# Differential attention with the merge of its two maps moved behind the product with the values

**Trace summary.** How to read it: one execution, slowest core, us unless ns; L and a number is a source line. 1 busy time by engine, 2 the same in 40 slices (tenths; PEclk the granted TensorE clock), 3 DMA queues, 4 the chain that set the end, 5 groups by cost and what they waited for, 6 DMA issues and landing times.

```text
span 2745.7 us, 48114 instructions; the slowest of 8 cores (2721.6 to 2745.7 us)
## 1 busy us (share of the span) xinstructions
PE 2189.0 (80%) x14026; PEld 1103.0 (40%) x14026; DVE 1509.2 (55%) x3082; ACT 1357.0 (49%) x2974; POOL 1137.6 (41%) x1922
## 2 busy tenths in 40 slices
PE   1588877767778979998758887777677798899998
PEld 0243434345445334443323444334444543344443
DVE  3267857857764642223553676676676557222255
ACT  2155656657776632223334565556677666122233
POOL 3035634465344015544550545365443520445343
PEclk9898988669789989999989888967787898999999
DMA  9514434369987965763952343434799798466344
GB/s 217 90 34 68 69 68 71 73 113 157 168 152 112 152 94 51 75 64 105 183 140 42 54 69 55 70 78 77 133 165 162 126 135 147 61 70 75 63 130 149
DMA packets 827576, 282.67 MB, mean 103 GB/s; under 512 B 782220, under 2 KB 811320, under 8 KB 826936
## 3 DMA queue, kind: packets, MB, share of 16 engines
q1 hardware_dynamic: 685072, 228.85, 42.1%
q0 software_dynamic: 140672, 49.16, 17.6%
q10 hardware_dynamic: 1576, 1.59, 0.2%
HBM read 137.81 MB, written 25.18 MB: 59 GB/s over the span
## 4 chain that ended last, share of the span: by engine, by line
PE 49%; DVE 11%; issue 10%; POOL 9%; DMA 8%; SPq 7%; ACT 5%; DVEq 1%; POOLq 0%; ACTq 0%
PE ps L543 12%; PE ps L550 6%; PE ps L617 5%; DMA arena<-arena 5%; SPq L1532 5%; PE ps L707 4%; DVE arena L1038 4%; PE ps L630 3%; DVE arena L1019 3%; PE ps L589 3%; PE ps L562 3%; POOL arena L1330 2%; PE ps L711 2%; PE ps L623 2%; PE ps L686 2%
## 5 line engine op out<-in xcount | busy, mean ns | idle before, releaser
L1019 DVE TENSOR_SCALAR_CACHE_REDUCE arena<-ps 128x1024 f32<-128x1024 f32 (+7 forms) x512 | 496.1, 989 | 265.4 <-PE ps L711 103.6
L707 PE MATMUL ps<-arena 96*128 96x512 bf16 (+7 forms) x1280 | 420.6, 405 | 201.1 <-DVE arena L1019 196.9
L858 ACT ACTIVATE arena<-arena 128x1152 f32<-128x1152 f32 (+15 forms) x256 | 306.2, 1201 | 152.3 <-DVE arena L1019 151.9
L543 PE MATMUL ps<-arena 128*128 128x512 bf16 x1536 | 366.5, 382 | 14.8 <-SPq L515 14.8
L864 ACT ACTIVATE arena<-arena 128x1152 bf16<-128x1152 f32 (+15 forms) x256 | 306.3, 1197 | 138.6 <-DMA arena<-arena 83.9
L1184 DVE SCALAR_TENSOR_TENSOR arena<-arena,ps 128x512 f32<-128x512 f32 x192 | 132.0, 687 | 385.3 <-ACT arena L922 385.3
L922 ACT ACTIVATE arena<-ps 128x512 f32<-128x512 f32 x192 | 114.7, 598 | 416.3 <-PE ps L550 416.3
L1019 DVE TENSOR_SCALAR_CACHE_REDUCE arena<-ps,arena 128x128 f32<-128x128 f32 (+7 forms) x256 | 208.6, 817 | 166.0 <-PE ps L714 85.0
L617 PE MATMUL ps<-arena 128*128 128x512 bf16 x832 | 210.8, 403 | 74.7 <-SPq L515 37.3
L1330 POOL TENSOR_TENSOR arena<-arena 128x512 f32<-128x512 f32 x96 | 127.6, 1330 | 335.4 <-ACT arena L805 335.2
L630 PE MATMUL ps<-arena 128*128 128x256 bf16 x1536 | 208.4, 296 | 48.8 <-DMA arena<-w_in 21.6
(11 more groups left out here) (185 smaller groups left out, 3832.3 us busy)
## 6 DMA issues: line engine op xcount, KB each, us to landing
arena<-w_in POOLq DMA_DIRECT2D x68, 256.0 KB, 7.0
arena<-x SPq DMA_DIRECT2D x32, 512.0 KB, 10.9
arena<-arena SPq DMA_TRANSPOSE x588, 3.6
x_scr<-arena SPq DMA_DIRECT2D x16, 512.0 KB, 3.3
arena<-x_scr SPq DMA_DIRECT2D x16, 512.0 KB, 4.4
out<-arena SPq DMA_DIRECT2D x16, 512.0 KB, 3.3
u_scr<-arena SPq DMA_DIRECT2D x14, 512.0 KB, 3.2
arena<-u_scr SPq DMA_DIRECT2D x14, 512.0 KB, 6.0
```

The costliest lines, as they stand in the source:

```text
L543: pe.matmul(PS(pg), WG[wb][:, kc, br, :], hT[:, kc, tb * 512:(tb + 1) * 512], start=kc == 0, stop=kc == 7)
L707: mm = pe.matmul(ps[:, 0:b - a], q, kr[hd % 2][p0:p0 + K, a:b], start=True, stop=True)
L858: ins = act.activation(out=buf[:, 0:N], in_=buf[:, 0:N], func=AF.Exp, scale=-1.0, bias=mn[:, 4 * (n % 4) + 2 * m + (last // 2):4 * (n % 4) ...
L1019: dve.tensor_scalar(out=buf[:, c0:c0 + w], in0=PSP((pair + 2 * p) % 4)[:, 0:w], scalar1=0.0, scalar2=start, op0=ALU.add, op1=ALU.min, accu ...
```

**Starting point.**

- time, median of 3 runs: 2752.1 us (2746.9 to 2849.8)
- profiled execution, its own time: 2747.1 us
- its span, slowest core: 2745.7 us (cores: 2721.6 to 2745.7)
- TensorE matmul busy: 2189.0 us, 80%
- VectorE busy: 1509.2 us, 55%
- ScalarE busy: 1357.0 us, 49%
- GpSimd busy: 1137.6 us, 41%
- granted TensorE clock, mean over the span: 0.879 of full speed

**Reference program.**

```python
s = jnp.einsum('bqhmd,bkhmd->bhmqk', qb, kf) * scale        # m: two maps a head
s = jnp.where(rel >= 0, s + bias[None, :, None], NEG)
pm = jax.nn.softmax(s, axis=-1)
w = pm[:, :, 0] - lam * pm[:, :, 1]
return jnp.einsum('bhqk,bkhe->bqhe', w.astype(v.dtype), v)  # v: 128 columns a head
...
oa = (rms_norm(oa, da_subln[l]) * (1.0 - lam_init)).reshape(B, S, DA_WIDTH)
```

**Modification.** Both maps go through the transposes and the product on their own. ScalarE writes each map's exponentials as bf16 straight into a buffer of its own, SyncE transposes both, TensorE multiplies both with the values into neighbouring 128-column slices of a bank (two jobs a bank, where there were four), and VectorE merges the two outputs of a pair of jobs from PSUM. ScalarE's squares for the norm read the merged rows from SBUF, and its copy out of PSUM is gone. The transposed maps need more places, so they are laid over buffers that are free at that time, with waits where those are taken over; some units are put elsewhere in the order, one group of them (`bv` 0) from the last head of stage a to the first of b.

```diff
-    ("a", 2): [("lat", t) for t in range(16)] + four("aq", 3) + four("ak", 3) + four("kv"),
-    ("a", 3): four("bq", 0) + four("bk", 0) + four("bv", 0),
-    ("b", 0): eight("bz", 0) + four("bq", 1) + four("bk", 1),
+    ("a", 2): four("aq", 3) + [("lat", t) for t in range(16)] + four("ak", 3) + four("kv"),
+    ("a", 3): four("bq", 0) + four("bk", 0),
+    ("b", 0): eight("bz", 0) + four("bv", 0) + four("bq", 1) + four("bk", 1),
...
         def product(n):
...
-                for j in range(i + 1):
-                    mm = pe.matmul(PS(bank)[:, (n % 4) * 128:(n % 4 + 1) * 128], pt[:, j, :],
-                                   v_all[hd // 2][:, j, (hd % 2) * 128:(hd % 2 + 1) * 128], start=j == 0, stop=j == i)
-                o_free[bank] = (s_O, (l, n // 4))
+                for m in range(2):
+                    if m == 1:
+                        pt = PTV(n, 1)
+                        pe.wait_ge(s_PT[pb_no(n, 1)].h, s_PT[pb_no(n, 1)].at(l, n, 1))
+                    k = 2 * (n % 2) + m
+                    for j in range(i + 1):
+                        mm = pe.matmul(PS(bank)[:, k * 128:(k + 1) * 128], pt[:, j, :],
+                                       v_all[hd // 2][:, j, (hd % 2) * 128:(hd % 2 + 1) * 128], start=j == 0, stop=j == i)
+                o_free[bank] = (s_O, (l, n // 2))
...
         def probs(n):
...
-                    ins = act.activation(out=buf[:, 0:N], in_=buf[:, 0:N], func=AF.Exp, scale=-1.0,
...
-                ins.then_inc(s_P.h, s_P.mark(l, n))
+                    wait_turned(act, l, n, m)
...
+                    act.activation(out=PBV(n, m)[:, 0:N], in_=SB[s_slots(n)[m]][:, 0:N], func=AF.Exp, scale=-1.0,
...
+                                   ).then_inc(s_P.h, s_P.mark(l, n, m))
...
         def minima(n):
...
-                    if st == "a" and n >= 2 and m == 0:
-                        dve.wait_ge(s_W.h, s_W.at(l, n - 2))
+                    if st == "a" and n >= 2:
+                        dve.wait_ge(s_P.h, s_P.at(l, n - 2, m))
...
         def merge(n):
...
-            dve.scalar_tensor_tensor(out=PB[slot4(n)][:, 0:N], in0=b[:, 0:N], scalar=c, in1=a[:, 0:N], op0=ALU.mult, op1=ALU.add
-                                     ).then_inc(s_W.h, s_W.mark(l, n))
+            o = Ocp[s // 8][:, s % 8 - 1:s % 8 + 1, :]
+            oo = PS(bank).rearrange("p (k m c) -> p k m c", m=2, c=128)
+            dve.tensor_copy(out=o, in_=oo[:, :, 0, :]).then_inc(s_nw.h, s_nw.mark())
...
+            for k in range(2):
+                ins = dve.scalar_tensor_tensor(out=o[:, k, :], in0=oo[:, k, 1, :], scalar=cc[:, c0 + 2 + k:c0 + 3 + k], in1=o[:, k, :],
+                                               op0=ALU.mult, op1=ALU.add)
+            ins.then_inc(s_O.h, s_O.mark(l, gi))
...
-            if 1 <= n <= NJ and JOBS[n - 1][0] == "a":
-                merge(n - 1)
+            for j in DUE.get(n - 2, []):
+                if JOBS[j][0] == "a" and j % 2 == 1:
+                    merge(j)
...
         def turn_probs(n):
...
+            for m in maps(n):
...
+                sp.dma_start_transpose(out=PTV(n, m), in_=PBV(n, m)[:, 0:pt_blocks(n) * 128]).then_inc(s_PT[k].h, s_PT[k].mark(l, n, m, by=16))
```

More of the change, by code:

```diff
@@ L113, in spread @@
             total = total * 0.9
-        if hk == ("b", 0):
-            total = total * 0.5
         done = 0
@@ L122, in spread @@
                 due = max(due, (4, 7, 9, 11, 13, 15, 16)[min(n, 6)])
+            if hk == ("b", 0):
+                k = n - NA
+                due = (1, 2, 4, 6, 9, 12, 14, 16, 17, 18, 19, 20)[min(k, 11)] if p == len(pieces(JOBS[n])) - 1 else done
             if (n, p) == slots[-1][:2]:
@@ L253, in emit @@
     s_P = sem("probs")
-    s_W = sem("probs_merged")
     s_PT = [sem("dma_probs_transposed_%d" % i) for i in range(4)]
     s_V = sem("pv_done")
-    s_O = sem("o_copied")
+    s_O = sem("o_merged")
     s_Od = sem("u_bc")
@@ L321, in emit @@
     rdB = f32(4)
-    d1 = f32(4)
+    d1 = f32(8)
     cc = f32(8)
@@ L368, in emit @@
     PB = [b16(2048), b16(2048), b16(1024), b16(1024)]
-    PT0 = [b16(16, 128), b16(16, 128), b16(8, 128), b16(8, 128)]
+    o_pt = top[0]
+    b16(6144)
     qr = [b16(S_), b16(S_)]
@@ L390, in emit @@
     krraw = f32(NT, 32)
-    PTX = [vb16(o_g, 16, 128), vb16(o_g + 4096, 8, 128)]
     bC = vb16(o_tr, 2, 8, 256)
@@ L401, in emit @@
     szC1 = vb16(o_l + 8192, NT, 256)
-    PTC = [vb16(o_l + 16384, 8, 128), vb16(o_l + 18432, 8, 128)]
     hnq = [b16(256), b16(256)]
@@ L440, in slot4, with maps, pb_no, PBV @@
         return (0, 2, 1, 3)[n % 4]
-    PT = PT0 + PTX + PTC
-    def pt_no(n):
+    def maps(n):
+        return (0, 1) if JOBS[n][0] == "a" else (0,)
+    def pb_no(n, m):
+        return 2 * m + n % 2 if JOBS[n][0] == "a" else n % 4
+    def PBV(n, m):
+        return PB[(0, 2, 1, 3)[pb_no(n, m)]]
+    def pt_off(n, m):
         st = JOBS[n][0]
         if st == "a":
-            return slot4(n)
-        if st == "b":
[L450 to L454, removed]
-    for n_ in range(NJ):
-        PTPREV[n_] = last_.get(pt_no(n_))
-        last_[pt_no(n_)] = n_
+            if n % 4 == 0:
+                return o_pt + 4096 * m
+            if n % 4 == 1:
+                return o_pt + 8192 + 2048 * m
+            if n % 4 == 2:
+                return (o_l + 4096 if n < 34 else o_v) + 4096 * m
+            return (o_l + 12288 if n < 47 else o_sz if n < 51 else o_g) + 2048 * m
+        if st == "b":
+            return ((o_pt, o_pt + 4096, o_g) if n % 2 == 0 else (o_pt + 8192, o_pt + 10240, o_g + 4096))[(n // 2 + 1) % 3]
+        return (o_pt, o_pt + 4096, o_pt + 8192, o_pt + 10240, o_l + 16384, o_l + 18432)[n % 6]
+    def pt_blocks(n):
+        return 8 if JOBS[n][0] == "c" else tile_of(JOBS[n][0], JOBS[n][2]) + 1
+    def PTV(n, m):
+        return vb16(pt_off(n, m), pt_blocks(n), 128)
+    PTPREV, PBPREV = {}, {}
+    used_, last_ = [], {}
+    for n_ in range(NJ):
+        for m_ in maps(n_):
+            a_ = pt_off(n_, m_)
+            b_ = a_ + pt_blocks(n_) * 256
+            over = [j for j, a, b in used_ if a < b_ and a_ < b]
+            PTPREV[(n_, m_)] = max(over) if over else None
+            used_.append((n_, a_, b_))
+            PBPREV[(n_, m_)] = last_.get(pb_no(n_, m_))
+            last_[pb_no(n_, m_)] = (n_, m_)
     def s_slots(n):
@@ L462, in s_slots, with wait_turned, o_bank @@
         return (slot4(n),)
-    def wait_turned(h, l, n):
-        if n >= 4:
-            h.wait_ge(s_PT[n % 4].h, s_PT[n % 4].at(l, n - 4))
+    def wait_turned(h, l, n, m):
+        if PBPREV[(n, m)] is not None:
+            k = pb_no(n, m)
+            h.wait_ge(s_PT[k].h, s_PT[k].at(l, *PBPREV[(n, m)]))
+    def o_bank(n):
+        return 4 + (n % 2 if JOBS[n][0] == "c" else (n // (2 if JOBS[n][0] == "a" else 4)) % 2)
     def gate_of(st, hd):
@@ L721, in product @@
             st, hd, s = JOBS[n]
-            bank = 4 + (n % 2 if st == "c" else (n // 4) % 2)
-            if bank in o_free and (st == "c" or n % 4 == 0):
+            bank = o_bank(n)
+            if bank in o_free and (st == "c" or n % (2 if st == "a" else 4) == 0):
                 fs, fk = o_free[bank]
                 pe.wait_ge(fs.h, fs.at(*fk))
-            pt = PT[pt_no(n)]
-            pe.wait_ge(s_PT[n % 4].h, s_PT[n % 4].at(l, n))
+            pt = PTV(n, 0)
+            pe.wait_ge(s_PT[pb_no(n, 0)].h, s_PT[pb_no(n, 0)].at(l, n, 0))
             if st == "a":
@@ L830, in finish @@
             elif kind == "bv":
+                if u == ("bv", 0, 0):
+                    act.wait_ge(s_V.h, s_V.at(l, NA - 1))
                 ins = act.activation(out=vB[u[1]][:, 4 * u[2]:4 * u[2] + 4, :], in_=PS(b).rearrange("p (t a) -> p t a", a=128), func=AF.Copy)
@@ L843, in probs @@
                 act.wait_ge(s_T.h, s_T.at(l, n, 0))
-                wait_turned(act, l, n)
+                wait_turned(act, l, n, 0)
                 src = PSP(PAIR[n]).rearrange("p (a b) -> p a b", b=256)
@@ L855, in probs @@
                     act.wait_ge(s_T.h, s_T.at(l, n, last - 1 + m))
-                    buf = SB[s_slots(n)[m]]
-                    dcol = d0[:, hd % 2, s:s + 1] if m == 0 else d1[:, n % 4:n % 4 + 1]
-                    ins = act.activation(out=buf[:, 0:N], in_=buf[:, 0:N], func=AF.Exp, scale=-1.0,
-                                         bias=mn[:, 4 * (n % 4) + 2 * m + (last // 2):4 * (n % 4) + 2 * m + (last // 2) + 1], accum_out=dcol)
-                ins.then_inc(s_P.h, s_P.mark(l, n))
+                    wait_turned(act, l, n, m)
@@ L861, in probs @@
+                    dcol = d0[:, hd % 2, s:s + 1] if m == 0 else d1[:, n % 8:n % 8 + 1]
+                    act.activation(out=PBV(n, m)[:, 0:N], in_=SB[s_slots(n)[m]][:, 0:N], func=AF.Exp, scale=-1.0,
+                                   bias=mn[:, 4 * (n % 4) + 2 * m + (last // 2):4 * (n % 4) + 2 * m + (last // 2) + 1], accum_out=dcol
+                                   ).then_inc(s_P.h, s_P.mark(l, n, m))
             else:
```

(70 more changed lines are left out.)

**Forecast.** The first mixer was taken to turn from VectorE's pace to TensorE's. Per layer, 52 us of products less 46 of waits (+6), less 19 for the clock, gave about -13, -26 in all: 2726 us, 8 times in 10 between 2660 and 2785.

**After the run.** New time over old: 0.9897, so faster.

The changed kernel takes 2726.1 us (median of 17 runs, 2713.0 to 2941.0); the kernel before, run beside it, 2835.6 us (17 runs, 2742.2 to 2955.5). Some executions of either kernel run with one die at a lower clock, and they carry these medians; the ratio of the undisturbed runs is **0.9897, 95% interval 0.9866 to 0.9929**, that is some 28 us of 2750, faster by 1.0%.

A forecast was written before the change was run, and what follows sets the result against it.

The forecast's parts named there:

- 544 more products a layer take 52 us and cannot hide, less 19 for the clock: 66 us in all: First mixer, TensorE: doing the product twice adds about 52 us a layer, unhidden at 80% busy; 19 us counted back for clock.
- Two thirds of TensorE's 69 us of waits a layer go, 92 us in all: First mixer: with VectorE's wide merge gone, 46 of the 69 us a layer that scores wait for VectorE's minima come back.
- The clock rises from 0.84 to 0.90: First mixer: a TensorE kept fed is granted 0.90, so 404 us of matmul work cost 377; 19 of 27 us counted.
- The doubled transposes should fit, for the DMA share is 0.36: First mixer, DMA: transposes double but should fit at a share of 0.36; no time was added for them.
- VectorE's new merge takes 1.9 us a pair, 61 us a layer: First mixer, VectorE: 32 merges of two 128-column outputs a layer, 61 us; VectorE falls from 304 to about 235 us.
- The strongest way to the other side: First mixer: clock stays 0.84, waits only move, products cost some 40 us a layer; about 2830 us; over 2% slower given 0.10.

**Why the prediction was right in sum and not in its terms.**

The main cause of the measured gain (ratio 0.9897, about 28 us) is that VectorE's wide merge no longer stands between the minima of one job and the next. With such a pass put back and all else as changed, stage a took 1010 us in place of 887, and TensorE's waits for the minima in the first layer went from 32.4 back to 69.5 us (69.0 in the kernel before). The forecast was 2726 us, 26 less than before, with that cause.

What TensorE did in stage a, from the first projection to the last product with the values (us, mean of 8 cores, both layers added; one execution of each kernel):

| kernel | length | TensorE busy | TensorE idle | granted clock |
|---|---|---|---|---|
| before | 926.8 | 731.1 | 195.7 | 0.834 |
| before, with the units in the new order | 920.7 | 724.0 | 196.7 | 0.836 |
| changed | 887.4 | 741.1 | 146.3 | 0.897 |
| changed, the wide pass put back | 1010.1 | 780.3 | 229.7 | 0.855 |
| changed, 960 of the 1088 added products left out | 850.4 | 709.2 | 141.2 | 0.854 |
| the same, the second map's transposes mostly left out too | 840.5 | 703.1 | 137.4 | 0.861 |

The forecast's steps, one by one, for both layers:

- *544 more products a layer take 52 us and cannot hide, less 19 for the clock: 66 us in all.* This is the step that failed: the added work's price, net of the clock, was mis-sized. TensorE's busy time rose by 10 us, and by 17 against the kernel before with the units in the new order. The added products took 62 us by their own rows where 104 were forecast, since one took 76 ns in place of 96; and the other matmuls took 46 us less than with the new order alone, at a clock of 0.897 in place of 0.836, where 38 had been counted for the clock in all. Leaving out 960 of the 1088 brought 37 us. That they cannot hide was right: TensorE's idle time was 146 us with them and 141 without. They were cheap because without them the other matmuls took 28 us longer, at 0.854. Why a product became cheaper by more than the clock's part was not isolated.
- *Two thirds of TensorE's 69 us of waits a layer go, 92 us in all.* Too much. The scores' waits for the minima fell from 133 to 64 us, about half, so VectorE still paces part of the scores; and the latent projections' waits for ScalarE rose by 17. TensorE's idle time fell by 49 us.
- *The clock rises from 0.84 to 0.90.* Right: 0.90 and 0.91 in the two layers. The sum counted only part of it, 19 of 27 us a layer.
- *The doubled transposes should fit, for the DMA share is 0.36.* They nearly do: leaving out most of the second map's blocks brought 10 us more in stage a, with the share going from 0.66 to 0.45, but the intervals of the two times overlap.
- *VectorE's new merge takes 1.9 us a pair, 61 us a layer.* It took about 1.5 us, 45 us for 30 of a layer's 32.
- Not in the sum at all: the new order of the units, -9 us of time when done alone, and the stages behind, where b grew by 5 us and c by 9. The 9 came from one place of transposed probabilities that stage c had to wait for until stage b had read it; with only that order altered the time fell to 0.9852 of before. The 5 us of stage b were not traced to a wait.

So stage a changed by +10 of work and -49 of idle time, -39 in all, where the forecast had +66 and -92, -26 in all; +14 behind it leave -25 in the attention stages. Two errors of 56 and 43 us and the 14 us behind cancelled, so that the sum came out right was luck: by the ratio the changed kernel is at 2724 us (0.9897 of 2752.1).

The strongest way to the other side was put as waits that only move and a clock that stays, 2830 us. The waits moved in part, 17 of 69 us to projections that wait for ScalarE, and the clock rose. A time like that, 2838 us, came only with the wide pass put back, which is another mechanism.

The mean granted clock of stage a went from 0.834 to 0.897 with the change. The Trainium skill says in "TensorE: Matmul & The Clock Gate", under "What's actually happening", that a gate sets the array's clock by how busy the engine has recently been, at 1.2 or 2.4 GHz. The trace agrees for the change as a whole, with TensorE busy 78.9% of the stage before and 83.5% after. The stage means do not show it for the other runs: 83.4% with most of the added products left out, at 0.854, and 77.2% with the pass put back, at 0.855.

**What to carry to other kernels.**

An engine that is busy two thirds of the time can still set the pace, if a long pass of it stands between two steps that another engine needs in turn: here each microsecond of wide pass put back cost 0.65 us of stage time (123 us for two times 94.4). Price added matmuls in a stage with idle TensorE by the clock that they will bring, not by the one that the idle stage had: here 960 of them, 60 us by their own rows, cost 37, and not because they filled idle time. And after buffers are laid over each other anew, look at the first jobs of the next stage in the DMA queue's waits: one place that was needed before it had been read cost 9 us, against a gain of 28.

**What the runs showed of the hardware.**

Work added to TensorE raised its granted clock, and so cost less than its own instructions took. With 480 products a layer left out of stage a their own rows shrank by 60 us (166.1 to 106.2, mean of 8 cores, both layers), but TensorE's busy time fell by only 32 (741.1 to 709.2): the other matmuls, the same ones, took 603.0 us in place of 575.0, at a mean clock of 0.854 in place of 0.897. Idle time hardly changed (146.3 to 141.2 us), and neither did the busy share of the stage (83.5% and 83.4%), so in these runs the busy share of a stage did not tell its clock.
